# Norm sums of squares moved from VectorE to TensorE, and a new interleaving of the modulation slots

### Which function is being tuned?

```python
def rmsnorm(x, g):
    y = x * rsqrt(mean(square(x), axis=-1, keepdims=True) + EPS)
    return y * g

x = x + pos_embed_2d(256)                        # (1, 256, 2048)
mod_lat = silu(c) @ w_mod + b_mod                # w_mod: 2048 x 12288
mod_ctx = silu(c_ctx) @ w_mod + b_mod
sh1, sc1, ... = split(mod_lat, 6); csh1, csc1, ... = split(mod_ctx, 6)
h_ctx = rmsnorm(ctx, norm1_g) * (1 + csc1) + csh1
parts_ctx = split(h_ctx @ w_in)
h     = rmsnorm(x, norm1_g) * (1 + sc1) + sh1
parts = split(h @ w_in)
...                                              # attention, Fourier, MLP, then the second block
```

### What does the change do?

The squares no longer go to buffers of their own and VectorE no longer adds them. ScalarE writes each quad of squares to one of two halves of `tmp`, and TensorE sums all four quads of a norm in one accumulation (`norm_quad`), alternating with the modulation slots; ScalarE refills a half when its quad has been summed. The scaling of x and of ctx by the reciprocal root is done in one run of four each, and ScalarE's first use waits for the whole run. From then on the modulation slots, the turns and the conversions of weight pieces stand in another order between the `token_piece` calls. The order of the loads is the same.

```diff
@@ -136,10 +136,9 @@
             "region_h", 32768,
             [("hh", [P, KT, NT], f32r), ("hl", [P, KT, NT], f32r)],
             [("xN", [P, 2, D], f32), ("gN", [P, 2, D], f32)])
-        (ch, cl, sqx, sqc, lab, keb, tq, state, dft, smid, mh, ml, _, dh, dl, hf) = overlay(
+        (ch, cl, lab, keb, tq, state, dft, smid, mh, ml, _, dh, dl, hf) = overlay(
             "region_a", 32768 + 512,
             [("ch", [P, KT, NT], f32r), ("cl", [P, KT, NT], f32r)],
-            [("sqx", [P, KT, NT], f32), ("sqc", [P, KT, NT], f32)],
             [("lab", [P, 2, KEYW], f32), ("keb", [P, 2, KEYW], f32), ("tq", [P, 2, KEYW], f32),
              ("state", [P, 2, HEADS, DV], f32), ("dft", [P, 2, 2 * NT], f32),
              ("smid", [P, HEADS, DV], f32)],
@@ -189,7 +188,7 @@
         raw_full = [sem(f"raw_full{s}") for s in range(NWIDE)]
         acc_free = [sem(f"acc_free{i}") for i in range(2)]
         names = """hi_n lo_n used mod_used cz_ok c_in par_in con_in x_in ctx_in csig_ok csl_ok cv_ok xt_sb xn_ok ma_ok mo_ok mod_acc macc_n sgm_ok gate_out gate_in0 gate_in1 sg_in
-            sq_ok sq_add ms_ok rt_ok rs_ok tm_ok t2_ok hi_ok lo_ok mod_a mod_b eps_ok gla_in dft_in mrow_ok
+            sq_ok ms_ok rt_ok rs_ok tm_ok t2_ok hi_ok lo_ok mod_a mod_b eps_ok gla_in dft_in mrow_ok
             mT_ps nat_v a_self v_self
             lr_one z_ps ln_ok la_ok cum_ps kexp_ok qexp_ok ke_ok qk_ok qkT_ps qkT_sb sc_ps sc_sb u_ps
             st_ok sm_ok dec_ok o_ok oss_ok ort_ok ons_ok oT_ps ot_ok ohi_ok olo_ok p_ps p_sb y_ps yhi_ok ylo_ok
@@ -484,20 +483,29 @@
                                         start=begin and t == 0, stop=end and t == 3)
             return last
 
-        def norm_squares(act, src, dst, ready=None):
+        def norm_squares(act, k, src, ready=None):
             for q in range(4):
+                n = 4 * k + q
+                if n >= 2:
+                    act.wait_ge(S["ms_ok"], n - 1)
                 if ready:
                     act.wait_ge(S[ready], q + 1)
-                nc.scalar.activation(dst[:, 4 * q:4 * q + 4, :], src[:, 4 * q:4 * q + 4, :], ACT.Square)\
+                nc.scalar.activation(tiles(tmp[:, q % 2, :]), src[:, 4 * q:4 * q + 4, :], ACT.Square)\
                     .then_inc(S["sq_ok"], 1)
 
-        def norm_sum(pe, k, bank, part):
-            pe.wait_ge(S["sq_add"], 3 * k + 3)
-            ones_sum(pe, bank[:, 0:NT], part[:, 0:4, :].rearrange("p t n -> p (t n)"), True, True)\
-                .then_inc(S["ms_ok"], 1)
+        def norm_quad(pe, k, bank, q):
+            pe.wait_ge(S["sq_ok"], 4 * k + q + 1)
+            for t in range(4):
+                last = nc.tensor.matmul(bank[:, 0:NT], ones[:, :], tmp[:, q % 2, t * NT:(t + 1) * NT],
+                                        start=q + t == 0, stop=q + t == 6)
+            last.then_inc(S["ms_ok"], 1)
+
+        def norm_sums(pe, k, bank):
+            for q in range(4):
+                norm_quad(pe, k, bank, q)
 
         def norm_root(act, k, bank, n=D, e=0):
-            act.wait_ge(S["ms_ok"], k + 1)
+            act.wait_ge(S["ms_ok"], 4 * k + 4)
             if k:
                 act.wait_ge(S["rs_ok"], k)
             nc.scalar.activation(root[:, :], bank[:, 0:NT], ACT.Sqrt, bias=eps[:, e:e + 1],
@@ -677,23 +685,29 @@
             nc.scalar.activation(csig[:, :, :], pcol("c", 0, 2 * KT).rearrange("p (v k) -> p v k", v=2),
                                  ACT.Sigmoid).then_inc(S["csig_ok"], 1)
             act.wait_ge(S["eps_ok"], 3)
-            norm_squares(act, xT, sqx, "xt_sb")
+            norm_squares(act, 0, xT, "xt_sb")
             norm_root(act, 0, acc[0])
             act.wait_ge(S["ctx_in"], 16)
-            norm_squares(act, ctxT, sqc)
+            norm_squares(act, 1, ctxT)
             norm_root(act, 1, mp[0])
             C = lambda *a, **k: conv_hi(act, *a, **k)
 
             def first(q, v):
                 hi, src = ((hh, xT), (ch, ctxT))[v]
                 act.wait_ge(S["ma_ok"], q + 1)
-                act.wait_ge(S["xn_ok"], 4 * v + q + 1)
+                if q == 0:
+                    act.wait_ge(S["xn_ok"], 4 * v + 4)
                 apply_act(act, 2 * q + v, [(hi, src, lambda kt: mpre[:, v, 1, kt:kt + 1],
                                             lambda kt: mpre[:, v, 0, kt:kt + 1], 4 * q, 4)])
-            for q in range(4):
-                for v in range(2):
-                    C(st, 2, met=0)
-                    first(q, v)
+            C(st, 2, met=0)
+            first(0, 0)
+            C(st, 2, met=0)
+            first(0, 1)
+            for q in range(1, 4):
+                C(st, (0, 3, 3, 2)[q], met=0)
+                first(q, 0)
+                first(q, 1)
+                C(st, (0, 1, 1, 2)[q], met=0)
             C(st, 4, met=16)
 
             def evict_ctx(i, dst):
@@ -1065,18 +1079,11 @@
                 if kt % 4 == 3:
                     last.then_inc(S["xt_sb"], 1)
 
-            def scaled(v, part, quads):
-                for q in quads:
+            def scaled(v, part):
+                dve.wait_ge(S["rs_ok"], v + 1)
+                for q in range(4):
                     x = part[:, 4 * q:4 * q + 4, :]
                     nc.vector.tensor_tensor(x, x, rbc(v), ALU.mult).then_inc(S["xn_ok"], 1)
-
-            def square_adds(k, part):
-                for q in range(1, 4):
-                    dve.wait_ge(S["sq_ok"], 4 * k + q + 1)
-                    if q > 1:
-                        dve.wait_ge(S["sq_add"], 3 * k + q - 1)
-                    nc.vector.tensor_tensor(part[:, 0:4, :], part[:, 0:4, :], part[:, 4 * q:4 * q + 4, :],
-                                            ALU.add).then_inc(S["sq_add"], 1)
 
             def mod_gain(q):
                 dve.wait_ge(S["mo_ok"], 2 * q + 2)
@@ -1087,35 +1094,30 @@
                 last.then_inc(S["ma_ok"], 1)
             dve.wait_ge(S["par_in"], 16)
             dve.wait_ge(S["con_in"], 16)
-            square_adds(0, sqx)
             mod_row(dve, 0)
+            norm_rstd(dve, 0)
             mod_out(dve, 0)
-            norm_rstd(dve, 0)
-            dve.wait_ge(S["rs_ok"], 1)
-            scaled(0, xT, (0, 1))
-            square_adds(1, sqc)
-            scaled(0, xT, (2, 3))
+            scaled(0, xT)
+            mod_row(dve, 1)
             norm_rstd(dve, 1)
-            mod_row(dve, 1)
             mod_out(dve, 1)
             mod_gain(0)
             C(2, met=0)
             apply_lo(dve, 0, hh, hl, 0)
-            dve.wait_ge(S["rs_ok"], 2)
-            scaled(1, ctxT, (0,))
+            scaled(1, ctxT)
             C(2, met=0)
             apply_lo(dve, 1, ch, cl, 0)
-            scaled(1, ctxT, (1, 2, 3))
             for q in range(1, 4):
                 mod_row(dve, 2 * q)
                 mod_out(dve, 2 * q)
+                C((0, 2, 2, 1)[q], met=0)
                 mod_row(dve, 2 * q + 1)
                 mod_out(dve, 2 * q + 1)
                 mod_gain(q)
-                C(2, met=0)
+                C(1, met=0)
                 apply_lo(dve, 2 * q, hh, hl, 4 * q)
-                C(2, met=0)
                 apply_lo(dve, 2 * q + 1, ch, cl, 4 * q)
+                C((0, 1, 1, 2)[q], met=0)
             dve.wait_ge(S["lo_ok"], 8)
             nc.vector.memset(lrT[:, :], 1.0).then_inc(S["lr_one"], 1)
             dve.wait_ge(S["csl_ok"], 1)
@@ -1702,35 +1704,41 @@
             pe.wait_ge(S["cv_ok"], 1)
             pe.wait_ge(S["eps_ok"], 3)
             pe.wait_ge(S["con_in"], 16)
-            def mod_slots(n):
-                for _ in range(n):
+            for n in range(2):
+                for s in range(4):
                     mod_slot(pe, st)
-            mod_slots(3)
-            norm_sum(pe, 0, acc[0], sqx)
-            mod_slots(1)
-            mod_turn(pe, 0)
-            mod_slots(2)
-            norm_sum(pe, 1, mp[0], sqc)
-            mod_slots(2)
+                    norm_quad(pe, n, (acc[0], mp[0])[n], s)
+                    if n and s == 1:
+                        mod_turn(pe, 0)
             mod_turn(pe, 1)
-            mod_slots(1)
             for i, evictions in ((0, 1), (1, 2)):
                 acc_wait(pe, st, i, evictions)
 
+            def mod_slots(upto):
+                while st.m < upto:
+                    mod_slot(pe, st)
+            mod_slots(9)
             for q in range(4):
-                more = q < 3
                 pe.wait_ge(S["lo_ok"], 2 * q + 1)
                 token_piece(pe, st, 0, 4 * q, None)
-                mod_slots(2 * more)
+                mod_slots((11, 22, 32, 32)[q])
+                if q in (1, 2):
+                    mod_turn(pe, 2 * q + 2)
                 token_piece(pe, st, 0, 4 * q + 2, None)
-                mod_slots((1 if q == 0 else 2) * more)
+                mod_slots((13, 24, 32, 32)[q])
+                if q == 0:
+                    mod_turn(pe, 2)
+                elif q == 2:
+                    mod_turn(pe, 7)
                 pe.wait_ge(S["lo_ok"], 2 * q + 2)
```

(10 more changed lines are left out.)

### What does the profiler show before the change?

One profiled execution on the slowest core, in us unless ns is written; L12 is line 12 of the kernel. 1 busy time (PEld: TensorE's weight loads), 2 busy tenths in 40 slices (PEclk: granted clock), 3 DMA queues, 4 the chain that ended last, 5 costly groups with the idle time before them and its releaser, 6 DMA issues.

```text
span 2640.4 us, 42534 instructions
## 1 busy us (share of the span) xinstructions
PE 2574.8 (98%) x18912; PEld 2406.5 (91%) x18912; DVE 1656.5 (63%) x1987; ACT 1130.9 (43%) x1285; POOL 11.2 (0%) x24
## 2 busy tenths in 40 slices
PE   6999999999998999999999999999899999999998
PEld 3688798799998999999999999899899889988996
DVE  5366676467785755555555568776667647764775
ACT  3322555344343433434434454054455435543554
POOL 0000000000000000000000000000000000000000
PEclk8999999999999999999999999999999999999999
DMA  9976565478875755555555555445455555555553
GB/s 393 365 242 234 204 223 194 149 256 299 305 289 178 272 206 183 185 191 184 184 191 186 183 190 176 148 163 178 151 185 188 189 189 192 187 197 188 188 178 118
DMA packets 77224, 547.76 MB, mean 207 GB/s; under 512 B 8849, under 2 KB 8977, under 8 KB 12273
## 3 DMA queue, kind: packets, MB, share of 16 engines
q1 hardware_dynamic: 74304, 533.53, 57.1%
q0 software_dynamic: 2448, 11.01, 1.1%
q10 hardware_dynamic: 288, 0.50, 0.1%
HBM read 539.77 MB, written 5.24 MB: 206 GB/s over the span
## 4 chain that ended last, share of the span: by engine, by line
PE 94%; DVE 3%; ACT 1%; DMA 1%; issue 0%; SPq 0%; POOL 0%; DVEq 0%; ACTq 0%
PE acc L287 22%; PE acc L285 22%; PE acc L289 22%; PE acc L342 5%; PE acc L305 5%; PE acc L306 5%; PE acc L307 5%; PE mp L372 1%; PE mp L305 1%; PE mp L307 1%; PE mp L306 1%; PE mp L1848 1%; DMA raw<-in_w_mod 1%; DVE macc L416 1%; PE mp L483 1%
## 5 line engine op out<-in xcount | busy, mean ns | idle before, releaser
L253 DVE TENSOR_TENSOR wlo<-raw,whi 128x1024 fp32r<-128x1024 f32 x773 | 935.6, 1223 | 703.8 <-ACT whi L243 701.2
L243 ACT ACTIVATE whi<-raw 128x1024 fp32r<-128x1024 f32 x773 | 811.3, 1058 | 1192.7 <-PE acc L289 890.8
L285 PE MATMUL acc<-hh,whi 128*128 128x256 f32 x3296 | 927.1, 281 | 3.1 <-DVE wlo L253 3.1
L287 PE MATMUL acc<-hl,whi 128*128 128x256 f32 x3296 | 919.8, 279 | 0.0
L289 PE MATMUL acc<-hh,wlo 128*128 128x256 f32 x3296 | 916.5, 278 | 0.0
L285 PEld LDWEIGHTS acc<-hh,whi 128*128 128x128 f32 x3296 | 619.5, 188 | 8.5 <-DVE wlo L253 4.0
L287 PEld LDWEIGHTS acc<-hl,whi 128*128 128x128 f32 x3296 | 620.8, 188 | 1.5 <-issue 1.0
L289 PEld LDWEIGHTS acc<-hh,wlo 128*128 128x128 f32 x3296 | 618.3, 188 | 0.0
L287 PE MATMUL acc<-ml,whi 128*128 128x256 f32 x1536 | 431.1, 281 | 0.0
L285 PE MATMUL acc<-mh,whi 128*128 128x256 f32 x1536 | 428.3, 279 | 1.6 <-DVE wlo L253 1.6
L289 PE MATMUL acc<-mh,wlo 128*128 128x256 f32 x1536 | 427.0, 278 | 0.0
(11 more groups left out here) (314 smaller groups left out, 2199.0 us busy)
## 6 DMA issues: line engine op xcount, KB each, us to landing
raw<-in_w_in SPq DMA_DIRECT2D x98, 1024.0 KB, 4.9
raw<-in_w_mod SPq DMA_DIRECT2D x96, 1024.0 KB, 5.3
raw<-in_w_up SPq DMA_DIRECT2D x88, 1024.0 KB, 4.9
raw<-in_w_mlp_in SPq DMA_DIRECT2D x64, 1024.0 KB, 4.9
raw<-in_w_mlp_out SPq DMA_DIRECT2D x64, 1024.0 KB, 4.9
raw<-in_w_down SPq DMA_DIRECT2D x44, 1024.0 KB, 4.8
raw<-in_w_out SPq DMA_DIRECT2D x32, 1024.0 KB, 4.9
raw<-in_w_fourier_out SPq DMA_DIRECT2D x8, 1024.0 KB, 5.9
```

Source lines behind the costliest of these rows:

```text
L243: nc.scalar.activation(whi[:, r, :], raw_slot(k)[:, 2 * GC * j:2 * GC * (j + 1)], ACT.Copy)\
L253: nc.vector.tensor_tensor(wlo[:, r, :], raw_slot(k)[:, 2 * GC * j:2 * GC * (j + 1)], whi[:, r, :].bitcast(f32), ALU.subtract).then_inc(S[" ...
L285: nc.tensor.matmul(dst, whi[:, r, cols], hi[:, kt, :], start=begin, stop=False, skip_group_check=True)
L287: nc.tensor.matmul(dst, whi[:, r, cols], lo[:, kt, :], start=False, stop=False, skip_group_check=True)
```

### What were the times without the change?

| | |
|---|---|
| time, median of 3 runs (lowest to highest) | 2642.22 us (2640.7 to 2642.68) |
| the profiled execution: its own time / span of the core | 2642.22 us / 2640.4 us |
| busy: PE (matmul) / DVE (VectorE) / ACT (ScalarE) | 2574.8 / 1656.5 / 1130.9 us |
| the chain that ended last | PE 94%, DVE 3%, ACT 1%, DMA 1% |
| mean HBM rate over the span | 206 GB/s |

### Did it help?

Change in run time: +0.87%.

The changed kernel takes 2663.57 us, the median of 4 runs (2660.76 to 2665.26), against 2641.46 us for the kernel before beside it: 22.1 us more, ratio 1.0087 with a 95% interval of 1.0072 to 1.0102. The profiled execution, another one, took 2666.43 us and spans 2664.6 us on the core, 24.2 us more than the profiled one of the kernel before.

The account below looks back on a forecast made before the run. The prediction took TensorE to bound the first 130 us; +2.3 us (start), -2.4 us (row-copy waits) and +2 us (slot waits) summed to about +2 us, 2644 us, no difference of note, range 2637 to 2651 us.

Parts of the forecast that it names:

- The start of the projection: First projection piece, at 47.86 us before, was put at about 50 us: +2.3 us.
- The last sum: Norms' chain: the alternating sums and slots end at some 42 us, where the old second sum ended at 38.7 us.
- the first slot and sum: Norms' chain from 14.67 us: one pair at the low rate (5.7 us), seven at the high one (3.0 us each).
- The slow case that the prediction named: Norms' quads: clock stays at 0.50, first piece some 18 us later, 2660 us; chance of slower 0.25.
- The turns: Behind the first piece: turns moved behind other work remove three waits for the row copy, 0.8 us each: -2.4 us.
- The waits for slots: Behind the first piece: slots asked for earlier and a load buffer released about 3.5 us later add +2 us.
- a ring that hides part of it: Weight loads: the six-buffer ring hides part of the buffer's later release, about 3.5 us; no size of its own.
- The choice of bound: First 130 us: TensorE decides, beside weight loads and norms' chain, nearly full from the first piece (19.18 of 20 us).
- the start and the idle time: First projection piece onward: the end moves only by its start (+2.3 us) and the idle time behind it (-2.4, +2 us).

### Why was the prediction wrong?

**The start of the projection: right in its mechanism; its size isn't settled.** The prediction let the first projection piece start 2.3 us later, because TensorE sums eight quads of squares instead of two. Against the one profiled execution of the kernel before it came 1.07 us later (48.93 against 47.86 us). But with the same old norm sums, and only TensorE's later order changed, another execution started it at 45.91 us, and six executions with the new norm sums started it between 48.44 and 49.08 us: these starts differ by 0.6 to 3.2 us. The last sum was forecast to end at about 42 us and ended at 41.8 us. It delayed the piece by way of VectorE: the reciprocal of ctx's root (42.37 to 44.12 us) stands ahead of the first quad's gain, which came at 44.18 us instead of 43.11 us. Only the first slot and sum ran slow (1.94 and 3.78 us), as forecast. TensorE was then hardly idle between slots and sums (25.2 of 26 us busy from 14 to 40 us), and the granted clock was 1.00 from 32 to 36 us, where it had been 0.50 before; a sum took 1.99 us against 3.78 us at 0.50. The Trainium skill's page "TensorE: Matmul & The Clock Gate", in Part 1: The HAM clock gate, says that the throttled state is the default and that activity releases it; these rows agree, and so does the 0.50 from 76 to 80 us, behind a stretch with 1.65 us busy in 4. The slow case that the prediction named, a clock held at 0.50 through the quads, didn't happen; the loss came in another way.

**The turns: the waits went, and it was worth nothing.** A turn is TensorE's transposition of a finished modulation row, for which VectorE first copies the row out. By moving the turns behind other work the waits for that copy, 2.4 us in three times from 48 us on, were to go, and they did: the wait is no longer among TensorE's waits. But one of the moved turns was put behind two slots that were still to land, and waited for those.

**The waits for slots: the step that failed.** The prediction gave +2 us, an estimate without a row for it, for slots that TensorE asks for earlier and for the run of four scalings together. Together they cost about 19 us (2663.57 against 2644.72 us with both undone). TensorE's new order alone, put into the kernel before, cost 16.5 us (2658.62 against 2642.16 us), and taken out of the changed kernel it gave 15.8 us back (2647.78 against 2663.57 us). This order is the main cause of the measured outcome. The scaling run is the second: split as before, it gave 6.7 us back (2656.86 us), and some 3 us where the old order had been put back as well (2647.78 against 2644.72 us). With both undone the kernel took 2644.72 us against 2642.61 us before, so the rest of the change, with the norm sums on TensorE, costs about 2 us, hardly clear of noise (interval 0.3 to 5.3 us).

**Why a few slots cost so much.** The prediction priced a slot that is asked for early as a wait of its own, with a ring that hides part of it. It left out what stands behind that wait in TensorE's list and leads back to the loads. The loads come in groups of eight modulation slots and two slots of projection weights. In the new order TensorE takes, in the first quad, two slots of the next group before it turns the last row of this one and before the quad's last projection piece, and in the second quad three before its last piece (ScalarE there waited 4.62 us for that piece). (A quad here is four of the 128-row tiles that the projection sums over; a projection slot is converted into high and low parts in four small conversion buffers.) The turn gives the gain for the next quad, behind which VectorE's next low part and ScalarE's last high part stand; the last piece frees the conversion buffer for that high part. Both have to be done before the buffer of a projection slot that has already landed comes free. So a wait for loads holds up the loads: from 84 to 88 us nothing was loaded at all, where the kernel before had sent its next loads at 79.23 us and the changed one sent them at 90.49 us. TensorE then waited again for slots that had left late: 13.7 us of waits from 50 to 140 us in which there had been none before. And the work behind the waits ran slower: in the same stretch its mean granted clock was 0.87 against 0.97. From the first projection piece to the first eviction of a projection, nearly the same matmuls took 18.9 us longer, 11.2 us of it in idle time and 7.7 us in busy time (96.70 against 89.03 us). The prediction counted the start and the idle time alone; this third part it put at nothing.

Two runs bear on this chain. With the last piece alone moved ahead of the slots the kernel took 2662.14 us, no gain: the turn still stood behind slots, and the last low part ended within 0.5 us of where it had. The trace of the changed kernel says why either alone gains little in that gap: ScalarE was done with the work behind the turn only 1.09 us before the piece freed its buffer. With the slots limited to those of the present load group ahead of turn and piece (five slots moved, two numbers altered) it took 2654.57 us, 9.0 us less. That is a good half of what the order costs. That the rest comes from the slots that this run still takes ahead of the next quad's first piece (four, then six) is an argument from the lists and wasn't run; the turn moved alone wasn't run either.

**The choice of bound.** That TensorE is nearly full was a true reading of the row of before, 19.18 of 20 us from 60 to 80 us. But the loads were running at a share of 0.89 in that row as well, and at 0.92 from 48 to 140 us. TensorE was full with the order of work that it had: with the new order alone, put into the kernel before, it was busy for 79.28 us of the 92 us from 48 to 140 us, against 89.56 us. A change of that order was a change of the thing that kept it full.

### What carries over to other kernels?

An order of work that suits arrival is worth more than one that hides short waits: 2.4 us of hidden waits were paid for with 16 us here, and part of that price was a slower clock behind the waits. Before a consumer of loads is moved forward in an engine's list, follow what stands behind it, and ask whether any of that frees a buffer that the next load needs; if it does, the wait feeds on itself. Limit what is taken ahead to the loads of the group at hand, and look in the DMA share for windows near zero while buffers hold data that has landed.

### What did the runs show of the hardware?

The added matmuls of the norms cost little. Twenty-four matmuls of 256 columns (in the profile 48 instructions) were added in a stretch in which TensorE had been busy for 22.5 of 34 us (14 to 48 us). There busy time rose by 6.3 us to 28.9 us, at a granted clock of 0.99 instead of 0.83, and the first piece moved by 1.07 us against the one profiled execution of the kernel before. With the norm sums and the new order of conversions alone the kernel took about 2 us more.

The column of the granted clock can read 1.00 while the work goes at the lower level: in the changed kernel it does so from 14 to 20 us, where the first slot took 1.94 us and the first sum 3.78 us, against 1.06 and 1.99 us from 20 us on. A slot took 1.93 us where the column reads 0.50 (76 to 80 us). So the duration of a known instruction is the surer sign at the start of a kernel.
